# A two-layer decoder step: the RWKV mixer mixes by column tile, joins its low-rank products, loads a stage ahead and awaits its stores at the end

### What does this kernel compute?

```python
def rwkv7_mixer(h, shift, wkv, mu, w0, w1, w2, a0, a1, a2, g1, g2, k_k, k_a, r_k, w_rkv, w_o, ln_w, ln_b):
    prev = jnp.concatenate([shift[:, None], h[:, :-1]], axis=1)
    xx = prev - h
    xr, xw, xk, xv, xa, xg = [h + xx * mu[j] for j in range(6)]
    r, k, v = xr @ w_rkv[0], xk @ w_rkv[1], xv @ w_rkv[2]          # 1024 x 1024 each
    w = -softplus(-(w0 + tanh(xw @ w1) @ w2)) - 0.5                # rank 64
    decay = exp(-exp(w))
    iclr = sigmoid(a0 + (xa @ a1) @ a2)                            # rank 64
    g = sigmoid(xg @ g1) @ g2                                      # rank 160
    kk = normalised per head of k * k_k
    k = k * (1.0 + (iclr - 1.0) * k_a)
    # scan over tokens, 16 heads of 64 x 64 state:
    #   sa = S @ -kk;  S = S * decay + sa (kk * iclr)^T + v k^T;  y = S @ r
    y = group_norm(y) * ln_w + ln_b + sum(r * k * r_k) * v
    return (y * g) @ w_o, h[:, -1], S_fin
```

### Which lines change?

- Token shift and the first mix go together by column tile (`ShiftMix`), inside the value product's stage; the first token tile's matmuls wait for one column tile at a time. With a mix, all evictions of that product are ScalarE's, while VectorE makes the second mix and copies the last tokens.
- The last tokens are transposed after the value product; their stores are awaited by the ScalarE eviction of the decay product, which overwrites their rows.
- The three low-rank products are one block with two sets of weight buffers; the four further mixes, the receptance product's and key product's among them, are made there by VectorE.
- `Early` holds two blocks of weights and their semaphores; value weights load during the norm, receptance weights in the low-rank block, key weights and the reset row in the receptance product, output weights in the group norm.
- Sample states load into `AR` during the chunked scan; the prompt state's transposes join theirs. Stores of both kinds of states are issued as their transposes finish and awaited after the output product.

The diff, cut; `transpose_all` has gained an optional wait (`ready`), stores and a smaller identity, and `gemm_transposed` and `residual_gemm` the arguments `early` and `loads` or `early`.

```diff
+class Early:
+
+
+    def __init__(self, ph, name, wt, parts):
+        self.wt, self.parts = wt, parts
+        self.w_in = [ph.sem(name + "w_in0"), ph.sem(name + "w_in1")]
+
+    def load(self, sp):
+        for b, w in enumerate(self.parts):
+            sp.dma_start(self.wt[:, b, 0:w.shape[0] // P, 0:w.shape[1]], w.rearrange("(k p) n -> p k n", p=P)
+                         ).then_inc(self.w_in[b], 16)
+
...
                 for s, (n, i) in enumerate(units):
                     src, w, tiles, evac = jobs[n]
-                    if mix:
-                        mix.ready(pe, src)
                     kt, (t0, m) = src.shape[1], TILES[i]
                     pe.wait_ge(w_in[n % 2], 16 * (n // 2 + 1))
                     if s >= 2:
                         pe.wait_ge(ev_done[s % 2], s // 2)
                     for k in range(kt):
+                        if mix and s == 0:
+                            mix.ready(pe, k)
                         last = pe.matmul(acc[0:m, s % 2, 0:w.shape[1]], src[:, k, t0:t0 + m],
                                          wt[:, n % 2, k, 0:w.shape[1]], start=(k == 0), stop=(k == kt - 1))
                     last.then_inc(mm_done, 1)
...
-                else:
+                elif not mix:
...
+class ShiftMix:
+
+
+    def __init__(self, ph, name, hT, xxT, shiftT, first, second, hl, vecT):
+        self.hT, self.xxT, self.shiftT, self.first, self.second, self.hl, self.vecT = hT, xxT, shiftT, first, second, hl, vecT
+        self.mixed = ph.sem(name)
+        self.shifted = ph.sem(name + "s")
+
+    def work(self, dve):
+        hT, xxT = self.hT, self.xxT
+        dve.tensor_scalar(xxT[:, :, 0:1], hT[:, :, 0:1], -1.0, None, ALU.mult)
+        for c in range(KD):
+            h = hT[:, c, SEQ:NTOK].rearrange("p (b t) -> p b t", b=NB)
+            x = xxT[:, c, SEQ:NTOK].rearrange("p (b t) -> p b t", b=NB)
+            dve.tensor_tensor(xxT[:, c, 1:SEQ], hT[:, c, 0:SEQ - 1], hT[:, c, 1:SEQ], ALU.subtract)
+            dve.tensor_tensor(x[:, :, 0], self.shiftT[:, c, :], h[:, :, 0], ALU.subtract)
+            dve.tensor_tensor(x[:, :, 1:DS], h[:, :, 0:DS - 1], h[:, :, 1:DS], ALU.subtract).then_inc(self.shifted, 1)
+            dve.wait_ge(self.shifted, c + 1)
+            mixed(dve, self.first[0], c, hT, xxT, self.vecT, self.first[1]).then_inc(self.mixed, 1)
+        for c in range(KD):
+            mixed(dve, self.second[0], c, hT, xxT, self.vecT, self.second[1])
+        dve.tensor_copy(self.hl[:, :, 0:1], hT[:, :, SEQ - 1:SEQ])
+        for k in range(KD):
+            dve.tensor_copy(self.hl[:, k, 1:9], hT[:, k, SEQ:NTOK].rearrange("p (b t) -> p b t", b=NB)[:, :, DS - 1])
+
+    def ready(self, pe, k):
+        pe.wait_ge(self.mixed, k + 1)
+
+
+def mixed(dve, out, c, hT, xxT, vecT, j):
+    return dve.scalar_tensor_tensor(out[:, c, :], xxT[:, c, :], vecT[:, c, R_MU + j:R_MU + j + 1], hT[:, c, :],
+                                    ALU.mult, ALU.add)
...
+def load_ranks(sp, job, w1, w1_in, w2, w2_in):
+    a, b = job[1], job[3]
+    sp.dma_start(w1[:, :, 0:a.shape[1]], a.rearrange("(k p) r -> p k r", p=P)).then_inc(w1_in, 16)
+    for k, r in ranks(a):
+        sp.dma_start(w2[0:r, k, :], b[k * P:k * P + r, :]).then_inc(w2_in, 16)
+
+
+def lora(nc, name, jobs, w1, w2, mid, w1_in, w2_in, remix, store, loads):
...
     with Phase(nc, name) as ph:
...
-class Mix:
...
         with engines(nc) as block:
             @block.vector
             def _(dve):
-                if mix:
-                    mix.work(dve)
+                for n, (out, mix) in enumerate(remix):
+                    if n:
+                        dve.wait_ge(m_mm, n)
+                    for c in range(KD):
+                        mix(dve, c).then_inc(mixed_s, 1)
 
             @block.sync
             def _(sp):
-                for n, (src, a, f, b, evac) in enumerate(jobs):
-                    if n:
-                        sp.wait_ge(m_mm, n)
-                    sp.dma_start(w1[:, :, 0:a.shape[1]], a.rearrange("(k p) r -> p k r", p=P)).then_inc(w1_in, 16)
-                    if n:
-                        sp.wait_ge(o_mm, KD * n)
-                    for k, r in ranks(a):
-                        sp.dma_start(w2[0:r, k, :], b[k * P:k * P + r, :]).then_inc(w2_in, 16)
-                    if store and n == 0:
-                        store(sp)
+                load_ranks(sp, jobs[1], w1[1], w1_in[1], w2[1], w2_in[1])
+                loads(sp)
+                sp.wait_ge(o_mm, KD)
+                load_ranks(sp, jobs[2], w1[0], w1_in[0], w2[0], w2_in[0])
+                store(sp, o_done)
...
+                                if n and k == 0 and h == 0:
+                                    pe.wait_ge(mixed_s, KD * (n - 1) + d + 1)
+                                last = pe.matmul(pm[0:r, k, h, 0:HALF], w1[n % 2][:, d, k * P:k * P + r],
...
             def _(sp):
-                for i in range(KD // 2):
-                    if i >= 2:
-                        sp.wait_ge(k_mm, 2 * (i - 1))
+                for i in range(2, KD // 2):
+                    sp.wait_ge(k_mm, 2 * (i - 1))
...
+                dve.wait_ge(reset_in, 16)
...
+            @block.sync
+            def _(sp):
+                for s in range(2):
+                    sp.wait_ge(y_done[s], 4)
+                states_in(sp)
+
...
+                early.load(sp)
...
+                wkB = pf.sb("wkB", [P, 2 * KD * 2 * P])
+                reset = pf.sb("reset", [P, NTOK])
+                s3 = pf.sem("reset_in")
+                c_in = pf.sem("c_in")
+                khf = kh[:, :, :].rearrange("p k t -> p (k t)")
+                early_k = Early(pf, "ek", pair(wkB, KD, 2 * P), [w_rkv[1][:, 0:2 * P], w_rkv[1][:, 2 * P:4 * P]])
                 with Phase(nc, name + "p") as pp:
                     hT = pp.sb("hT", [P, KD, NTOK])
                     xxT = pp.sb("xxT", [P, KD, NTOK])
                     xm0 = AR[:, :, 0, :]
                     gT = bh
-                    norm_transposed(nc, name + "n", x_dram, gain_cols, hT, ident)
-                    token_shift(nc, name + "ts", hT, xxT, vecT[:, :, R_SHIFT:R_SHIFT + 8])
-                    with Phase(nc, name + "sh") as psh:
-                        hl = psh.sb("hl", [P, KD, 9])
-                        hr = psh.sb("hr", [9, D])
-                        with engines(nc) as block:
-                            @block.vector
-                            def _(dve):
-                                dve.tensor_copy(hl[:, :, 0:1], hT[:, :, SEQ - 1:SEQ])
-                                for k in range(KD):
-                                    dve.tensor_copy(hl[:, k, 1:9], hT[:, k, SEQ:NTOK].rearrange("p (b t) -> p b t", b=NB)[:, :, DS - 1])
-                        transpose_all(nc, name + "st", [(hr[:, 512 * k:512 * k + 512].rearrange("t (j c) -> t j c", j=4),
-                                                        [hl[:, 4 * k + j, :] for j in range(4)]) for k in range(2)], ident)
-                        s = psh.sem("out")
-                        with engines(nc) as block:
-                            @block.sync
-                            def _(sp):
-                                sp.dma_start(outs["p_shift"][0], hr[0:1, :]).then_inc(s, 16)
-                                sp.dma_start(outs["s_shift"][0], hr[1:9, :]).then_inc(s, 16)
-                                sp.dma_start(cb[:, :], a["c_rwkv"]).then_inc(s, 16)
-                                sp.wait_ge(s, 48)
+                    hl = pp.sb("hl", [P, KD, 9])
+                    hr = cT[0:9, :, :].rearrange("p k t -> p (k t)")[:, 0:D]
+                    early_v = Early(pp, "ev", pair(khf, KD, 256), [w_rkv[2][:, 0:256], w_rkv[2][:, 256:512]])
+
+                    def norm_loads(sp):
+                        early_v.load(sp)
+                        sp.dma_start(cb[:, :], a["c_rwkv"]).then_inc(c_in, 16)
+
+                    norm_transposed(nc, name + "n", x_dram, gain_cols, hT, ident, loads=norm_loads,
+                                    xn=wkB[:, 0:2 * D].rearrange("p (b d) -> p b d", b=2))
 
                     def to_v(cols):
                         return lambda eng, psum, i, m: copy(eng, v_tok[0:m, i, cols], psum)
@@ -3352,14 +3380,10 @@
                             return act.activation(out, psum, f, bias=vecT[:, k, bias:bias + 1])
                         return evac
 
-                    mix0 = Mix(pp, "mixed0", hT, xxT, [(xm0, 3), (xm1, 5)], vecT)
-                    gemm_tokens(nc, name + "v", [(xm0, w_rkv[2][:, 256 * k:256 * k + 256], range(5),
-                                                  to_v(slice(256 * k, 256 * k + 256))) for k in range(4)], ncols=256,
-                                mix=mix0)
-                    lora(nc, name + "lg", [(xm1, a["rwkv_g1"][0], ACT.Sigmoid, a["rwkv_g2"][0], to(gT, ACT.Copy))])
                     g_out = pp.sem("g_out")
 
-                    def store_gate(sp):
+                    def store_gate(sp, o_done):
+                        sp.wait_ge(o_done, KD)
```

(197 more changed lines are left out.)

51 lines of the change are left out of this document (13 added, 38 removed).

### What did one profiled run look like?

The page is one execution under the profiler, slowest core; times in us unless marked ns, Lnnn a source line. Parts: engine busy times, 40 slices in busy tenths (PEclk is TensorE's granted clock), DMA queues, the critical chain, the costliest instruction groups (busy, mean ns, idle before and its releaser), DMA issues. The chain is left out here.

```text
span 5169.5 us, 54501 instructions
## 1 busy us (share of the span) xinstructions
PE 4271.8 (83%) x19446; PEld 3100.0 (60%) x19446; DVE 3154.8 (61%) x6811; ACT 1019.6 (20%) x2112; POOL 1939.5 (38%) x1564
## 2 busy tenths in 40 slices
PE   6987678889888888895885999884889888888886
PEld 5464447776555555564564888763666555555564
DVE  1315531788787878775119433244588788877866
ACT  0103210152111111111013222210144111111111
POOL 0001320106666666661004333211003666666664
PEclk9987779999999999997797988856899999999998
DMA  3320022339999999995110000102336999999998
GB/s 93 91 72 26 13 88 69 92 100 353 409 409 408 409 409 407 407 408 193 41 59 13 1 1 1 17 25 75 102 90 250 409 409 409 409 407 399 401 406 338
DMA packets 461742, 1126.68 MB, mean 218 GB/s; under 512 B 71932, under 2 KB 211933, under 8 KB 461014
## 3 DMA queue, kind: packets, MB, share of 16 engines
q0 software_dynamic: 184320, 671.17, 32.7%
q1 hardware_dynamic: 277158, 452.09, 25.1%
HBM read 1071.34 MB, written 54.47 MB: 218 GB/s over the span
## 5 line engine op out<-in xcount | busy, mean ns | idle before, releaser
L485 POOL DMA_INDIRECT gg_rows<-in_peer_u,gg_idx x320 | 419.3, 1310 | 415.2 <-DVE gg_act_in L778 208.0
L485 POOL DMA_INDIRECT fg_rows<-in_peer_u,fg_idx x320 | 414.1, 1294 | 388.9 <-DVE fg_act_in L778 182.8
L1032 PE MATMUL gg_hid<-g_hT,gg_uT 128*128 128x256 f32 x2048 | 494.7, 397 | 0.0
L1032 PE MATMUL fg_hid<-f_hT,fg_uT 128*128 128x256 f32 x2048 | 490.6, 395 | 0.0
L796 DVE SCALAR_TENSOR_TENSOR fg_xacc<-fg_rows,fg_wgt,fg_xacc 128x1024 f32<-128x1024 f32 x320 | 412.2, 1288 | 103.3 <-DMA fg_rows<-in_peer_v,fg_idx 91.2
L1041 PE MATMUL fg_out<-fg_dv,fg_gl 128*128 128x512 f32 x1024 | 462.4, 594 | 8.1 <-DVE fg_gl L766 8.0
L1041 PE MATMUL gg_out<-gg_dv,gg_gl 128*128 128x512 f32 x1024 | 460.5, 592 | 3.1 <-DVE gg_gl L766 3.0
L796 DVE SCALAR_TENSOR_TENSOR gg_xacc<-gg_rows,gg_wgt,gg_xacc 128x1024 f32<-128x1024 f32 x320 | 412.3, 1289 | 76.0 <-DMA gg_rows<-in_peer_v,gg_idx 67.1
L1032 PEld LDWEIGHTS gg_hid<-g_hT,gg_uT 128*128 128x128 f32 x2048 | 403.9, 203 | 56.0 <-issue 0.5
L1032 PEld LDWEIGHTS fg_hid<-f_hT,fg_uT 128*128 128x128 f32 x2048 | 400.4, 201 | 54.7 <-issue 0.5
L778 DVE CUSTOM_DVE_ANT_0 fg_rows<-fg_rows,fg_px 128x1024 f32<-128x1024 f32 x320 | 390.5, 1224 | 67.7 <-DMA fg_rows<-in_peer_u,fg_idx 65.7
(11 more groups left out here) (620 smaller groups left out, 7004.0 us busy)
## 6 DMA issues: line engine op xcount, KB each, us to landing
fg_du<-in_peer_u SPq DMA_DIRECT2D x128, 512.0 KB, 9.0
fg_dv<-in_peer_v SPq DMA_DIRECT2D x128, 512.0 KB, 6.8
gg_du<-in_peer_u SPq DMA_DIRECT2D x128, 512.0 KB, 9.1
gg_dv<-in_peer_v SPq DMA_DIRECT2D x128, 512.0 KB, 6.8
scratch_gates<-fg_rows SPq DMA_DIRECT2D x32, 384.0 KB, 3.0
fg_gates<-scratch_gates SPq DMA_DIRECT2D x24, 512.0 KB, 9.0
scratch_gates<-gg_rows SPq DMA_DIRECT2D x32, 384.0 KB, 3.0
gg_gates<-scratch_gates SPq DMA_DIRECT2D x24, 512.0 KB, 9.0
```

Source lines behind the costliest of these rows:

```text
L485: pool.indirect_dma_start(out=ug[:, n % NSLOT, :], out_offset=None, in_=u_rows, in_offset=bass.IndirectOffsetOnAxis(ap=index(n), axis=0)). ...
L1032: last = pe.matmul(hid[:, b % 2, 0:DTOK], uT[:, b % 2, k, :], hT[:, k, STOK:NTOK], start=(k == 0), stop=(k == KD - 1))
```

### How fast was the old version?

| | |
|---|---|
| time, median of 3 | 5175.19 us |
| profiled execution | 5171.34 us, span 5169.5 us, mean granted TensorE clock 0.891 |
| TensorE matmul busy | 4271.8 us (83%) |
| VectorE / ScalarE / GpSimd busy | 3154.8 (61%) / 1019.6 (20%) / 1939.5 us (38%) |

### What was predicted before the run?

The prediction took the RWKV mixer to be bound by waits between stages behind full barriers, no engine being busy throughout. Removed waits of 93 us less 8 us given back left 85 us: 5090 us, 8 times in 10 between 5058 and 5122.

### What happened to the run time?

The kernel now needs 1.4% less time.

The changed kernel took 5105.54 us, the median of four runs (5089.80 to 5125.85), against 5176.31 us for the kernel before beside it (5173.59 to 5184.66): a ratio of 0.9859, 95% interval 0.984 to 0.9878. That is 70.8 us less.

A forecast was written before the change was run, and what follows sets the result against it.

The forecast's parts named there:

- The strongest objection: Value and receptance products drop from 2.4 to 1.2 GHz, each about 60 us longer: 5210 us; slower by over 0.2%: 0.03.
- Norm, shift and value product: Start of the RWKV mixer: the value product's 12.8 us wait for its first whole mix and 5.9 us of awaited shift stores go.
- 8 us given back: Value product: 8 us lost, as VectorE's pace feeds its first token tile and all its evictions fall to ScalarE.
- Low-rank products: Low-rank products: merging two blocks, with early mixes and weights, saves about one mix wait and one weight wait, 17 us.
- That the clock would rise: Gate's low-rank stretch, 56.59 us of matmuls at clock 0.67: full clock would take 19 us less; left open.
- Mix of the receptance product 7.3 us, reset row and key weights 12.7 us: Receptance and key products: waits for the mix, 7.3 us, and key weights, 9.7 us, go, with the reset row's 3.0 us load.
- Sample states: Before the sample scan: 16.0 us between the states' issue and the store behind go, by loading in the chunks' second half.
- Stores of the sample states: After the sample scan: of 15.7 us that these stores hold the queue, some 12 go, as issues overlap the transposes.
- Output weights: Output product: loading its weights early saves another weight wait, 9.7 us by estimate.

### Why was the prediction right in time and wrong in some of its terms?

**The main cause.** The change shortens the RWKV mixer by the waits at its stage borders, and the time reaches the end, because all stages follow one another: between the same events of the two profiles the shortened stages save 70.1 us, and the medians differ by 70.8. With the front half of the change alone (norm to features) the kernel took 40.6 us less than before, with the back half alone 27.5 us less; the whole change gained 68.9 us beside them (5110.33 against 5179.22 us). Single executions of the changed kernel differ by up to 44 us, so that the parts add up to within 1 us is in part luck. Matmul busy time in the profile did not fall, 4283 us against 4272.

**The forecast** was 5090 us, 85 us less, in a range of 5058 to 5122; 5105.54 us were measured, 71 us less. Direction and mechanism were right, the sum was 14 us too large, and 12 us of that lie in the last two of these terms. The strongest objection, that the products would fall from 2.4 to 1.2 GHz, did not come true: the value product is granted 1.00 in its steady part before and after, the receptance product's stage 0.97 against 0.93. Term by term:

- *Norm, shift and value product, 18.7 us less 8 us given back, 10.7 net.* Right in size: 10.6 us between the same events. The forecast took off TensorE's whole wait of 12.8 us for the first mix and gave 8 us back without a working, a net 4.8 us. The first unit needs all eight column tiles, so TensorE is now fed at VectorE's pace; with the wait for the whole mix put back, the rest of the change kept, the stage was only 4.3 us longer and the kernel took 5112.75 us. That agrees, but the 8 us was a guess that came out. The other 6 us are, by subtraction and not by a run, the token shift without a stage of its own and the shift stores and constants no longer awaited, less the transposes that now stand behind the product.
- *Low-rank products, 17 us by analogy with a mix wait and a weight wait elsewhere.* 14.8 us. Their own waits stood in the profile before, 7.1 us for a mix and 5.8 us for weights; both are gone. That the clock would rise had been left open: the gate's stretch was granted 0.68 against 0.67, the two products behind it 0.95 against 0.87.
- *Mix of the receptance product 7.3 us, reset row and key weights 12.7 us.* 17.7 us of 20. With the reset row and the key weights loaded late again the kernel took 5122.68 us, 12.4 us more, and the stretch that this acts on was 10.4 us longer; the wait for the weights was 9.6 us, as it was 9.7 us before.
- *Sample states, 16 us.* Right: 17.0 us in the profiles; with the states loaded late again the kernel took 18.8 us more, 15.8 us of it in the stretch that this acts on. The load lies inside the chunked scan and costs it nothing: the stretch that holds it took 196.23 us with it and 196.24 us without, at the same granted clock of 0.88.
- *Stores of the sample states, 12 us.* The first failed step: this and the whole group norm behind it saved 6.6 us. The first store is now issued 3.4 us after the last eviction of the scan and not 9.9 us after it, as the transposes overlap the issues (6.5 us), and the next stage's first issue no longer waits for them to land (3.9 us). The forecast put nothing against these 12 us for the stage behind. But eight issues still take 11.24 us on the queue, and the group norm's two rows of weights arrive later than they did: VectorE waits 2.8 us for them and GpSimd 6.8 us, where GpSimd waited 3.1 us and VectorE not at all. They are now issued behind stores that nobody awaited and ahead of the early output weights; which of the two delays them was not tried. With the collision of VectorE and GpSimd described below, 3.7 us went back (from the first issue of this stage to ScalarE's second square 21.2 us against 17.5).
- *Output weights, 9.7 us by analogy with the key weights.* The second failed step: 3.1 us. The wait in that stage had been 6.2 us, not 9.7, and behind it stood the next load: the rows of x, on which VectorE's first addition waits. That addition now comes 11.2 us after the stage's first issue and not 14.9, so TensorE, which starts at once, stops for 3.0 us until VectorE has made it. The row of that stage was there to read and was not. A row of waits and one of VectorE's timeline, kernel before:

```profile
PE rwg_acc L1213 <- DMA rwg_wt<-in_rwkv_w_o: 6.2, 1, 6.2
...
3580.14 0.75 DVE L2057 TENSOR_TENSOR r_v<-r_v,rwg_acc 128x256 f32<-128x256 f32 x2 [15.17 <-DMA r_v<-scratch_xs]
```

The same of the changed kernel, whose stage begins at 3522.50 us (before at 3565.24):

```profile
PE rwg_acc L1236 <- DVE r_v L2084: 3.0, 1, 3.0
...
3533.67 0.75 DVE L2084 TENSOR_TENSOR r_v<-r_v,rwg_acc 128x256 f32<-128x256 f32 x2 [11.45 <-DMA r_v<-scratch_xs]
```

Two stretches that the change leaves alone were 17.5 us longer in the profiled execution. Without them the profiles show 70.1 us saved, about what the medians show, though the profiled execution of the changed kernel is its slowest. In the chunked scan, 9.4 us longer, the matmuls are the same and took longer at a lower granted clock (0.87 for 0.91 and 0.76 for 0.85 in two of its stretches). In the second part of the sample scan, 64.22 us against 56.13, the clock (0.58 against 0.62) is the smaller half: 3.0 us more of matmuls and 5.1 us more of idle TensorE. There VectorE makes 16 masked products that TensorE waits for; one takes at most 0.69 us, but 1.4 to 1.6 us if GpSimd has begun an operation on the same tile just before. That happened to none of the 16 before, to five in both profiles of the changed kernel, and to two or three in five variants of it with a part of the change left out, where this part took 59.5 to 60.8 us. One of those variants was granted 0.58 as well and took 60.77 us, so the clock alone does not make the 64.22. Why the changed kernel runs into the collision and into the lower clock more often was not tried; the order of the two engines there hangs on differences of 0.01 to 0.3 us in their starts.

The Trainium skill, DMA: Bandwidth & Descriptors, section "Rules for kernel authors", advises to issue a load early, compute, and wait on its semaphore late. These runs agree: put back late, the states' load costs 18.8 us (15.8 in its stretch), the key weights and the reset row 12.4 us (10.4 in theirs). The group norm's rows of weights show the other side: with other transfers in flight around them they came 2.8 us too late for VectorE.

### What carries over to other kernels?

In a kernel of stages behind barriers, add up the waits at the stage borders: that sum is about what loading a stage ahead and awaiting stores at the end can bring; here 71 us came of the 85 forecast. Take each wait from its own stage and not from one like it (6.2 us where 9.7 had been put), and read which wait is next behind it there, since that one limits the gain (output product: 6.2 us of wait gone, 3.1 us gained). Feeding a product by column tile pays only the matmuls that overlap the feeding, here 4 us of a 12.8 us wait, when its first unit contracts over all tiles.

### What did the runs show of the hardware?

**The same instructions at another clock.** The changed kernel scattered from 5081.47 to 5125.85 us in eight runs, the kernel before from 5169.69 to 5184.66 us. The mean granted clock of those eight lay between 0.892 and 0.903. One stretch of the scan, the same 1226 matmuls with no load in it, took 177.4 us at a granted clock of 0.91, 181.1 us at 0.88 and 182.6 us at 0.87 in different kernels, and 182.6 and 181.0 us in two executions of the changed kernel. The Trainium skill, TensorE: Matmul & The Clock Gate, section "Part 1: The HAM clock gate", says that the number of matmuls run at the low clock varies from run to run of one kernel; the two executions with 181.0 and 182.6 us agree with it. That the scatter grew with the change stays open.

**VectorE beside GpSimd.** In the group norm the same 128x1024 operation of VectorE takes 1.22 us or 3.25 us. The changed kernel, timeline:

```profile
3461.59 1.23 DVE L3277 TENSOR_TENSOR rc_bt<-rc_bt,rfi_st 128x1024 f32<-128x1024 f32 x1
...
3468.21 0.25 DVE L3287 RECIPROCAL rfi_st<-rfi_st 128x16 f32<-128x16 f32 x1 [2.84 <-DMA rfi_ln<-in_rwkv_ln_b]
3468.32 2.34 POOL L3305 TENSOR_TENSOR rfi_bv<-rfi_bv,rfi_ln 128x1024 f32<-128x1024 f32 x1 [6.79 <-DMA rfi_ln<-in_rwkv_ln_b]
3468.49 3.25 DVE L3288 TENSOR_TENSOR rc_bt<-rc_bt,rfi_st 128x1024 f32<-128x1024 f32 x1
3470.62 2.88 POOL L3301 TENSOR_TENSOR rfi_bv<-r_v,r_bonus 128x1024 f32<-128x1024 f32 x1
3471.78 2.80 DVE L3289 TENSOR_TENSOR rc_bt<-rc_bt,rfi_ln 128x1024 f32<-128x1024 f32 x1
3473.58 3.20 POOL L3305 TENSOR_TENSOR rfi_bv<-rfi_bv,rfi_ln 128x1024 f32<-128x1024 f32 x1
3474.61 3.25 DVE L3291 TENSOR_TENSOR rfi_bv<-rfi_bv,rc_bt 128x1024 f32<-128x1024 f32 x1
```

The short one runs with GpSimd idle, the long ones with GpSimd at work. In the kernel before the three operations took 2.26, 3.25 and 1.22 us, since GpSimd had done one of its operations sooner; here they took 3.25, 2.80 and 3.25 us. A late load thus costs 2.8 us of waiting and another 2.6 us of slower work; 3.7 us of it remain, mostly because one 128x16 operation just ahead took 1.76 us before and 0.17 us here. In the sample scan a smaller pair shows that the order of the starts decides: VectorE's 64x512 operation takes 0.68 us if it starts before GpSimd's, which then takes up to 1.6 us in place of 1.0, and 1.4 to 1.6 us if GpSimd's has started first, be it by 0.01 us. The Trainium skill, GPSIMD Engine Reference, section "Specifications", names SBUF interfaces shared with VectorE, with contention for VectorE's instructions with two SBUF inputs; the operations shown here have two such inputs and agree.
